# The four partial rows of a modulation block are added by VectorE instead of by a copy and a summing product

### What does this kernel compute?

```
mod = (silu(c) @ w_ada + b_ada)                    # c: 2 vectors of 1024; w_ada: 1024 x 6144
sh1, sc1, g1, sh2, sc2, g2 = split(mod, 6)
shf, scf = split(silu(c) @ w_ada_f + b_ada_f, 2)   # w_ada_f: 1024 x 2048
...
merged = gates_a * (a @ w_a) + gates_b * (u_gated @ w_b)
x = x + g1 * (merged @ w_o)
h = modulate(rms_norm(x), sh2, sc2)
x = x + g2 * experts(h)
y = modulate(rms_norm(x), shf, scf)
```

### What does the change do?

The copy by ScalarE and the summing product by TensorE are taken out, with their semaphores and the two SBUF tiles of parts. VectorE adds the four partial rows to the bias with four additions that read PSUM, each but the last followed by a wait for its own end. TensorE's wait before it writes a block's bank again is now for VectorE's last addition of the block two before.

```diff
@@ tiles
-        parts = [rstdc[:, 0:BLK], view(O_V + KT * T, BLK)]
@@ TensorE
             def ada(m):
                 b = m % 2
                 pe.wait_ge(mod_in[b], 16 * (m // 2 + 1))
                 if m >= 2:
-                    pe.wait_ge(mod_copied, m - 1)
+                    pe.wait_ge(mod_added, m - 1)
...
-            def pick_mod(m):
-                b = m % 2
-                pe.wait_ge(mod_copied, m + 1)
-                if m >= 2:
-                    pe.wait_ge(mod_added, m - 1)
-                pe.matmul(PS[0:2, 6 + b, :], pick[:, :], parts[b], start=True, stop=True).then_inc(mod_picked, 1)
...
                 if 3 <= j < 3 + NB:
                     ada(j - 3)
-                if 4 <= j < 4 + NB:
-                    pick_mod(j - 4)
@@ ScalarE
-            for m in range(NB):
-                act.wait_ge(mod_ps, m + 1)
-                if m >= 2:
-                    act.wait_ge(mod_picked, m - 1)
-                act.activation(parts[m % 2], PS[:, 4 + m % 2, :], ACT.Copy).then_inc(mod_copied, 1)
@@ VectorE, add_bias(m)
-                dve.wait_ge(mod_picked, m + 1)
-                dve.tensor_tensor(mrow[:, b, :], PS[0:2, 6 + b, :], brow[:, b, :], ALU.add).then_inc(mod_added, 1)
+                dve.wait_ge(mod_ps, m + 1)
+                for q in range(4):
+                    ins = dve.tensor_tensor(mrow[:, b, :], PS[NSAMPLE * q:NSAMPLE * q + 2, 4 + b, :], mrow[:, b, :] if q else brow[:, b, :], ALU.add)
+                    if q < 3:
+                        then(ins)
+                ins.then_inc(mod_added, 1)
```

More of the change, by code:

```diff
@@ L234, in build @@
         bias_in = [sem("bias_in0"), sem("bias_in1")]
-        mod_ps, mod_copied, mod_picked = sem("mod_ps"), sem("mod_copied"), sem("mod_picked")
+        mod_ps = sem("mod_ps")
         mod_added = sem("mod_added")
```

### What did one profiled run look like?

The page is one execution under the profiler, slowest core; times in us unless marked ns, Lnnn a source line. Parts: engine busy times, 40 slices in busy tenths (PEclk is TensorE's granted clock), DMA queues, the critical chain, the costliest instruction groups (busy, mean ns, idle before and its releaser), DMA issues. The chain is left out here.

```text
span 1012.2 us, 11883 instructions
## 1 busy us (share of the span) xinstructions
PE 886.8 (88%) x4633; PEld 619.2 (61%) x4636; DVE 464.1 (46%) x694; ACT 169.2 (17%) x262; POOL 150.1 (15%) x180
## 2 busy tenths in 40 slices
PE   2899999999997979899999999817998898877846
PEld 1688885348887979776666544515666565544512
DVE  2329999999929361201112143571332233223127
ACT  3210113100142114500000011201121111101003
POOL 2000000000047083001111000002222222121110
PEclk9899999999998989999999999757999999989877
DMA  9912333003322133646758391434999999999943
GB/s 326 299 54 73 84 92 116 25 17 84 84 76 64 43 125 84 218 158 260 286 203 297 113 344 41 157 130 168 417 419 417 416 404 410 365 376 414 368 158 130
DMA packets 96116, 210.41 MB, mean 208 GB/s; under 512 B 10412, under 2 KB 52756, under 8 KB 87358
## 3 DMA queue, kind: packets, MB, share of 16 engines
q1 hardware_dynamic: 69776, 138.29, 37.5%
q10 hardware_dynamic: 13374, 37.03, 9.5%
q0 software_dynamic: 12912, 34.33, 9.3%
HBM read 206.31 MB, written 15.37 MB: 219 GB/s over the span
## 5 line engine op out<-in xcount | busy, mean ns | idle before, releaser
L515 PE MATMUL PS<-arena 128*128 128x272 f32 x1280 | 299.2, 395 | 4.2 <-issue 1.9
L515 PEld LDWEIGHTS PS<-arena 128*128 128x128 f32 x1280 | 243.1, 191 | 65.3 <-issue 14.1
L826 PE MATMUL PS<-arena 128*64 128x256 f32 (+1 forms) x1088 | 153.1, 404 | 26.1 <-issue 24.7
L1228 DVE SCALAR_TENSOR_TENSOR arena<-arena,VT x240 | 174.8, 807 | 0.0
L826 PEld LDWEIGHTS PS<-arena 128*64 128x64 f32 (+1 forms) x1088 | 114.3, 155 | 60.2 <-issue 34.8
L1605 POOL TENSOR_TENSOR wL<-arena,wH 128x1024 fp32r<-128x1024 f32 x16 | 38.2, 2408 | 282.6 <-ACT wH L978 282.5
L846 PE MATMUL PS<-arena 128*64 128x512 f32 (+1 forms) x272 | 72.7, 597 | 6.3 <-issue 4.6
L1502 DVE TENSOR_TENSOR arena<-PS,arena 128x256 f32<-128x256 f32 x20 | 8.5, 425 | 138.3 <-ACT arena L1067 138.3
L1679 POOL DMA_INDIRECT pairs<-arena,sidx x20 | 32.2, 1609 | 201.3 <-DVE arena L1518 201.3
L580 PE MATMUL PS<-gH,wH 128*128 128x272 f32 x256 | 55.1, 297 | 7.2 <-POOL wL L1605 5.6
L617 PE MATMUL PS<-arena 128*128 128x512 f32 x128 | 56.2, 592 | 2.2 <-ACT arena L949 1.9
(11 more groups left out here) (271 smaller groups left out, 790.1 us busy)
## 6 DMA issues: line engine op xcount, KB each, us to landing
arena<-w_gate SPq DMA_DIRECT2D x34, 1024.0 KB, 12.4
arena<-w_up SPq DMA_DIRECT2D x34, 1024.0 KB, 18.8
arena<-w_down ACTq DMA_DIRECT2D x30, 1024.0 KB, 21.2
arena<-w_in SPq DMA_DIRECT2D x40, 512.0 KB, 5.2
arena<-w_ada SPq DMA_DIRECT2D x4, 2048.0 KB, 20.8
vecs<-w_ada POOLq DMA_DIRECT2D x4, 2048.0 KB, 9.7
arena<-w_ada POOLq DMA_DIRECT2D x4, 2048.0 KB, 8.7
arena<-x_prompt SPq DMA_DIRECT2D x8, 512.0 KB, 10.5
```

The source lines that it names most:

```text
L515: last = pe.matmul(PS[:, bank + h, 0:H], tile_w[:, k, :], act[:, k, h * H:(h + 1) * H], start=(k == 0), stop=(k == KT - 1))
L826: last = pe.matmul(PS[h * rows:(h + 1) * rows, 2, n * DE:(n + 1) * DE], hG[:, b, k * SLOTS + h * rows:k * SLOTS + (h + 1) * rows], buf[r / ...
L1228: dve.scalar_tensor_tensor(out=total, in0=src, scalar=tap, in1=total, op0=ALU.mult, op1=ALU.add).then_inc(conv_step, 1)
```

### How fast was the old version?

| | |
|---|---|
| time of three runs, us | 1014.25 median (1013.29, 1014.25, 1018.42) |
| profiled execution: its own time, us | 1014.02 |
| its span, us | 1012.2 |
| granted TensorE clock, mean of the span | 0.944 |
| TensorE matmuls busy | 886.8 us, 88% of the span |
| VectorE busy | 464.1 us, 46% |
| ScalarE busy | 169.2 us, 17% |
| GpSimd busy | 150.1 us, 15% |

### What happened to the run time?

New time over old: 0.9957, so close to no change.

| | before | after |
|---|---|---|
| median of 20 runs each, us | 1014.79 | 1011.76 |
| lowest to highest, us | 1012.40 to 1024.41 | 1009.78 to 1015.67 |
| ratio after to before | | 0.9957, 95% interval 0.9939 to 0.9974 |
| profiled execution, its own time and span, us | 1014.02, 1012.2 | 1009.79, 1008.0 |
| VectorE busy, us | 464.1 | 487.8 |

The kernel became faster, by 3.0 us in the medians and by 0.43% (4.4 us) in the ratio, whose interval reaches from 2.6 to 6.2 us. The forecast was 8.2 us less, 1006 us. The measured time, 1011.76 us, lies above the upper end of its range, 1011, and the gain is in the band "within 0.5%", to which the forecast gave a chance of 0.18.

What follows compares the result with a forecast made beforehand. The prediction took TensorE to bound the stretch where the change acts: 10.4 us saved by eleven removed summing products, less 2.2 us of longer wait before the projection, gives 8.2 us; 1014.25 - 8.2 = 1006 us, within 1002 to 1011.

Steps and rivals of the forecast that it cites:

- TensorE bounds the stretch, so only its order of work counts: Where the change acts, TensorE's products follow without idle time; its order and the chain from last product to output projection count.
- A summing product is worth 0.95 us, eleven of them 10.4 us: On TensorE, between a block's partial products and the next big product; eleven removed before product 15 ends save 10.4 us.
- VectorE's three more additions a block are hidden in the loop: In the loop, VectorE's merge and four additions take 4.3 us a block, hidden under a TensorE product of 7.6 us.
- At the end they show, as 4.4 us from the last merge to the projection instead of 2.2: Behind the last product, the projection waits for the last block's additions: 4.4 us from the last merge's start, 2.2 us more.
- The sum of 10.4 less 2.2 us is kept, since projection, routing and loads start later in the order from these events: After the loop, projection, routing and expert weight loads follow in order, so the whole 8.2 us gain should be kept.
- The strongest way to a slower kernel is VectorE falling behind, for 1038 us: In the loop, TensorE waits 2.8 us in each of 12 blocks: 34 less 10.4 us, 1038 us; chance of slower 0.04.

### Why the forecast of 8.2 us was too large

The main cause of the measured outcome: the change takes 9.2 us of summing products out of TensorE's unbroken order of work, and gives 5.1 us of it back behind the last product, 2.2 us as a longer wait for VectorE and 2.9 us because the wait lets TensorE's clock fall to half. That leaves 4.2 us (9.22 - 2.16 - 2.90 = 4.16), and the way from the first block's partial products to the router's first product is shorter by just that in the trace (190.93 to 186.77 us). The times say 3.0 us in the medians and 4.4 by the ratio, with an interval of 2.6 to 6.2.

- "TensorE bounds the stretch, so only its order of work counts": right. TensorE has no idle time before its products in either trace. With eleven summing products put back that nobody read or waited for, the stretch was as long as before, 122.03 us, so ScalarE's copies and the chain over three engines had cost nothing.
- "A summing product is worth 0.95 us, eleven of them 10.4 us": right in kind, 13% too high. They were worth 0.84 us each, 9.2 us. The forecast took the distance from the summing product's start to the next product's start. What counts is by how much the distance between two things that are there both times shrinks: from the block's first partial product to the next big product it went from 2.69 to 1.85 us. The summing product began 1.74 us after the block (511.64 to 513.38), and the big product in its place now begins 1.85 us after it, so 0.11 us of the 0.95 stay. A likely reason is its longer weight load, 190 ns where that of the summing product took 85; no run shows that alone.
- "VectorE's three more additions a block are hidden in the loop": right. VectorE still stood idle for 5.2 us on average before each of the last eight merges, waiting for TensorE (42.0 us in all).
- "At the end they show, as 4.4 us from the last merge to the projection instead of 2.2": right, 4.38 us.
- "The sum of 10.4 less 2.2 us is kept, since projection, routing and loads start later in the order from these events": this is the step that failed. The sum had no term for TensorE's clock, and the term was 2.9 us. What stands behind kept its order but not its speed. TensorE had been busy without a pause for over 100 us, and the wait of 4.42 us was its one long pause there. The granted clock went from 1.00 to 0.50, from 2.4 to 1.2 GHz, and the projection's first 64 records took 30.60 us and not 27.70. A kernel in which TensorE did useless products during the same wait had those 64 records in 27.70 us at a clock of 1.00 and took 1007.4 us, 8.2 us less than the kernel before on its chip. That this equals the forecast is luck: in its trace the way to the router is 7.0 us shorter, 9.2 us less 2.2. The loads that start at the same moment were as heavy there, so they are not the cause.
- What remains of the miss is the 1.2 us by which the summing products were priced too high, and the noise of the times.
- "The strongest way to a slower kernel is VectorE falling behind, for 1038 us": it didn't come. TensorE waited for VectorE nowhere in the loop.

The Trainium skill, TensorE: Matmul & The Clock Gate, section "HAM oscillation — how this bites in real kernels", says that a long enough pause between matmuls, there a wait for a DMA, puts the engine back to its slow clock, so that the next work starts cold. This case's trace agrees, with a wait for VectorE in the DMA's place: 4.42 us idle, then granted clock 0.50.

Both parts given back depend on one block of twelve. With that block alone summed in the new way, in the kernel before, TensorE waited 4.42 us and the 64 records took 29.40 us. With the last block alone summed in the old way the kernel took 1006.5 us, 9.1 us less than the kernel before; with the last block's additions moved ahead of the last merge it took 1007.9 us, 8.2 us less than before on its chip.

### What carries over to other kernels?

When work moves from a busy engine to one with room, look at the last round of the loop: there the moved work has no product to hide under, and its whole chain stands before the next stage. Work whose inputs are ready sooner should be put before that round's own work, as moving four additions ahead of one merge showed. And price a new pause of TensorE in an otherwise unbroken run of matmuls twice, for its length and for the clock behind it: here a pause of 4.42 us cost 1.4 to 2.9 us of clock, and pauses up to 1.62 us cost none. What lies between the two was not measured.

### What did the runs show of the hardware that was not expected?

- One pause of 4.42 us before the output projection brought the granted clock down in all four traces that had it, and the loss that followed differed: 2.9 and 2.8 us in the changed kernel, 1.7 us with only the last block summed the new way, 1.4 us with the eleven unread products put back. Why it differs is open. In the changed kernel the clock was down before the projection began (0.81 in the stretch before it, then 0.50); in the kernel with only the last block summed the new way it was 1.00 through the wait and fell only once the projection ran (0.84, then 0.50). Pauses of 0.99 to 1.62 us at the same place left it at 1.00.
- A summing product by a 128 x 2 matrix, 512 columns, is drawn as 1.02 us in the timeline and cost TensorE 0.84 us.
- An addition on two partitions by 512 columns out of PSUM took 0.67 to 0.69 us on VectorE, and a chain of three, each waiting for the one before, 2.13 us: the wait for its own end costs VectorE 0.03 to 0.04 us.
